# Gate and up weights of experts 3 and 4 requested in quarters, and expert 1's gate and up products ahead of the first down product

**Trace summary.** How to read it: one execution, slowest core, us unless ns; L and a number is a source line. 1 busy time by engine, 2 the same in 40 slices (tenths; PEclk the granted TensorE clock), 3 DMA queues, 4 the chain that set the end, 5 groups by cost and what they waited for, 6 DMA issues and landing times.

```text
span 1483.3 us, 14991 instructions
## 1 busy us (share of the span) xinstructions
PE 1316.1 (89%) x5832; PEld 591.3 (40%) x5832; DVE 328.7 (22%) x1087; ACT 259.6 (18%) x569; POOL 120.2 (8%) x167
## 2 busy tenths in 40 slices
PE   9999999989998898898885998889989899899882
PEld 6656544533333333332223775533323333233220
DVE  0154225531111111111004222532111111111004
ACT  1123340021111111111113000112111111111113
POOL 3101020101000100000001000100100000000001
PEclk9999899899999999999997999889998999999996
DMA  9840634949999999999998444359999999999983
GB/s 220 215 171 21 175 106 156 400 183 422 418 422 421 419 422 419 422 419 418 422 365 298 159 171 172 125 209 387 421 417 423 420 420 421 419 421 421 419 332 99
DMA packets 94941, 474.30 MB, mean 320 GB/s; under 512 B 16147, under 2 KB 21827, under 8 KB 78484
## 3 DMA queue, kind: packets, MB, share of 16 engines
q1 hardware_dynamic: 82700, 456.65, 76.6%
q0 software_dynamic: 11104, 13.80, 3.6%
q10 hardware_dynamic: 1064, 2.86, 0.6%
HBM read 474.85 MB, written 22.52 MB: 335 GB/s over the span
## 4 chain that ended last, share of the span: by engine, by line
PE 40%; DMA 37%; SPq 8%; issue 7%; DVE 4%; POOL 2%; ACT 1%; ACTq 0%; POOLq 0%; DVEq 0%
DMA mem<-w_exp_up 35%; PE bank L1595 9%; PE bank L1592 7%; SPq L406 7%; PE bank L1717 6%; PE bank L1473 4%; PE bank L1607 4%; PE bank L1271 2%; ACT mem L648 1%; PE bank L1436 1%; PE bank L1299 1%; DVE mem L1221 1%; DMA mem<-y_rows 1%; PE bank L1543 1%; DMA mem<-w_attn_in 1%
## 5 line engine op out<-in xcount | busy, mean ns | idle before, releaser
L1595 PE MATMUL bank<-mem 128*64 128x512 f32 x1024 | 496.5, 642 | 86.0 <-DMA mem<-w_exp_up 86.0
L1592 PE MATMUL bank<-mem 128*64 128x512 f32 x1024 | 506.1, 644 | 2.9 <-ACT mem L648 2.9
L1595 PEld LDWEIGHTS bank<-mem 128*64 128x64 f32 x1024 | 145.1, 147 | 347.0 <-issue 217.2
L648 ACT COPY mem<-bank 64x512 f32<-64x512 f32 (+7 forms) x351 | 169.5, 503 | 566.9 <-PE bank L1607 194.5
L1607 PE MATMUL bank<-mem 128*64 128x512 f32 x1024 | 242.0, 605 | 2.1 <-DVE mem L1193 2.1
L1188 DVE TENSOR_TENSOR mem<-mem,bank 64x512 f32<-64x512 f32 x64 | 44.3, 692 | 608.7 <-ACT mem L651 608.7
L1592 PEld LDWEIGHTS bank<-mem 128*64 128x64 f32 x1024 | 141.4, 147 | 73.6 <-issue 65.2
L651 ACT ACTIVATE mem<-bank 64x512 f32<-64x512 f32 x64 | 37.7, 589 | 586.5 <-PE bank L1595 586.5
L1271 PE MATMUL bank<-mem 128*128 128x128 f32 (+4 forms) x790 | 114.2, 273 | 21.0 <-DVE mem L961 4.0
L1271 PEld LDWEIGHTS bank<-mem 128*128 128x128 f32 (+4 forms) x790 | 82.3, 158 | 119.2 <-issue 95.4
L1607 PEld LDWEIGHTS bank<-mem 128*64 128x64 f32 x1024 | 70.6, 138 | 122.2 <-issue 115.8
(11 more groups left out here) (189 smaller groups left out, 664.6 us busy)
## 6 DMA issues: line engine op xcount, KB each, us to landing
mem<-w_exp_gate SPq DMA_DIRECT2D x64, 2048.0 KB, 32.6
mem<-w_exp_up SPq DMA_DIRECT2D x64, 2048.0 KB, 31.3
mem<-w_exp_down SPq DMA_DIRECT2D x64, 2048.0 KB, 35.3
mem<-w_conv_in SPq DMA_DIRECT2D x6, 2048.0 KB, 19.1
mem<-w_attn_in SPq DMA_DIRECT2D x5, 2048.0 KB, 16.1
mem<-w_attn_out SPq DMA_DIRECT2D x1, 4096.0 KB, 16.3
mem<-cache_k_a SPq DMA_DIRECT2D x16, 256.0 KB, 2.6
mem<-y_rows SPq DMA_DIRECT2D x8, 512.0 KB, 6.3
```

What stands on the lines that cost most here:

```text
L648: return nc.scalar.copy(out, in_)
L1592: mm(out[0:CAP, :], x[:, c, :], wg[:, c, :], start=c == 0, stop=c == DC - 1)
L1595: last = mm(out[CAP:2 * CAP, :], x[:, c, :], wu[:, c, :], start=c == 0, stop=c == DC - 1)
```

**Starting point.**

| what | value |
|---|---|
| time, median of 3 runs | 1483.11 us (1478.77 to 1485.48) |
| profiled execution: its own time / its span | 1484.94 us / 1483.3 us |
| TensorE matmul busy | 1316.1 us, 89% of the span |
| bytes moved by DMA | 474.30 MB, mean 320 GB/s |
| weight queue (q1) | 82700 packets, 456.65 MB |
| DMA GB/s in the slices of the first layer's experts, from the tenth slice on | 183 422 418 422 421 419 422 419 422 419 418 422 365 |
| the same of the second layer's, from the twenty-seventh slice on | 209 387 421 417 423 420 420 421 419 421 421 419 332 |
| chain that ended last | PE 40%, DMA 37% (w_exp_up alone 35%), the weight requests of L406 7% |

**Computes.**

```python
for layer in range(DEPTH):
    ...                                   # token mixer, then layer_norm
    hdn = jax.nn.silu(xb @ w_gate[e]) * (xb @ w_up[e])   # 1024 -> 512, per expert e
    return hdn @ w_down[e]                               # 512 -> 1024
    ...                                   # weighted by the gates, added up, layer_norm
```

**Change tried.** Experts 3 and 4 of either layer get their gate and up weights in four parts of two chunks each. The first three parts are each requested when expert 0 (or 1) has used the same chunks of its own weights in that slot, counted by a new semaphore, `gu_part`; the last part waits for `gu_psum` as before. The gate and up products of expert 1 are issued right after those of expert 0; transposes of expert 0's hidden rows and its down product follow. A semaphore of the bias table (`rb_zero`) is merged into another (`rb_set`), with the same order of work.

```diff
+    def gate_up_loads(layer, i, u):
+        loads = [(l, e) for l in range(layer + 1) for e in range(NE if l < layer else 6 * i + u + 1)
+                 if slot_of(l, e) == slot_of(layer, u)]
+        return 16 * sum(PARTS if e in IN_PARTS else 1 for l, e in loads)
...
+    PARTS, IN_PARTS = 4, (3, 4)
+    PC = DC // PARTS
...
         def load_gate_up(layer, e):
+            if e in IN_PARTS:
+                for part in range(PARTS):
+                    if part < PARTS - 1:
+                        sp.wait_ge(gu_part, (PARTS - 1) * (len(IN_PARTS) * layer + e - 3) + part + 1)
+                    else:
+                        sp.wait_ge(gu_psum, NE * layer + e - 2)
+                    cs = slice(PC * part, PC * (part + 1))
+                    sp.dma_start(WG[k][:, cs, :], t["w_exp_gate"][layer, e].rearrange("(p c) f -> p c f", c=DC)[:, cs, :]).then_inc(ld_wg[k], 16)
+                    sp.dma_start(WU[k][:, cs, :], t["w_exp_up"][layer, e].rearrange("(p c) f -> p c f", c=DC)[:, cs, :]).then_inc(ld_wu[k], 16)
+                return
             if e >= 3:
                 sp.wait_ge(gu_psum, NE * layer + e - 2)
...
                     last = mm(out[CAP:2 * CAP, :], x[:, c, :], wu[:, c, :], start=c == 0, stop=c == DC - 1)
+                    if part_done is not None and c % PC == PC - 1 and c < DC - 1:
+                        last.then_inc(part_done, 1)
...
-            def step(i, u, before):
+            def step(i, u):
...
                 if e % 2 == 0 and e // 2 + 2 < NPAIR:
                     find_rows(e // 2 + 2)
+                if e == 1:
+                    hidden_turned(0, 0)
                 if e % 2 == 1 and e // 2 + 1 < NPAIR:
                     gathered(e // 2 + 1)
-                if before is not None:
-                    output(*before)
+                if e > 0:
+                    output((e - 1) // 6, (e - 1) % 6)
+                    hidden_turned(i, u)
...
-            step(0, 0, None)
-            output(0, 0)
-            for e in range(1, NE):
-                step(e // 6, e % 6, ((e - 1) // 6, (e - 1) % 6) if e > 1 else None)
+            for e in range(NE):
+                step(e // 6, e % 6)
             output(NE // 6, NE % 6 - 1)
```

More of the change, by code:

```diff
@@ L238, in build_in @@
     dve_own = sem("dve_own")
-    rb_zero, rb_set, tab_psum, tab_sb = (sem(n) for n in ("rb_zero", "rb_set", "tab_psum", "tab_sb"))
+    rb_set, tab_psum, tab_sb = (sem(n) for n in ("rb_set", "tab_psum", "tab_sb"))
     xT_psum, xT_evac, proj_psum, proj_evac = (sem(n) for n in ("xT_psum", "xT_evac", "proj_psum", "proj_evac"))
@@ L258, in build_in @@
     ld_wd = [sem(f"ld_wd{k}") for k in range(3)]
+    gu_part = sem("gu_part")
     oh_slot, oh_half, oh_ready, ix_psum, ix_ready, xg_T, xg_evac, gu_psum, silu_done, h_done, ht_T, ht_evac, dn_psum, y_evac = (
@@ L651, in silu @@
             return nc.scalar.activation(out, in_, ACT.Silu)
-        act.wait_ge(rb_zero, 1)
+        act.wait_ge(rb_set, 3)
         act.dma_start(RB[0:32, 0:16], t["rel_bias"]).then_inc(ld_rb, 16)
@@ L904, in _ @@
         dve.wait_ge(rb_set, 2)
-        V_.memset(RB[32:33, :], NEG).then_inc(rb_zero, 1)
+        V_.memset(RB[32:33, :], NEG).then_inc(rb_set, 1)
         def evac_ktok(g):
@@ L1587, in chunk, with gate_up @@
                 return x.rearrange("n (p c) -> n p c", c=DC)[:, :, c]
-            def gate_up(x, wg, wu, out, up_ready=None):
+            def gate_up(x, wg, wu, out, up_ready=None, part_done=None):
                 for c in range(DC):
@@ L1638, in step, with hidden_turned @@
                 wait(pe, h_done, E - 1)
-                pe.wait_ge(ld_wg[s], slot_loads(layer, i, u))
+                pe.wait_ge(ld_wg[s], gate_up_loads(layer, i, u))
                 gate_up(XGT[v][:, :, CAP * k:CAP * k + CAP], WG[s], WU[s], bank[2 + k],
-                        (ld_wu[s], slot_loads(layer, i, u))).then_inc(gu_psum, 1)
+                        (ld_wu[s], gate_up_loads(layer, i, u)), gu_part if e + 3 in IN_PARTS else None).then_inc(gu_psum, 1)
                 if e % 2 == 0 and e // 2 + 2 < NPAIR:
                     find_rows(e // 2 + 2)
+                if e == 1:
+                    hidden_turned(0, 0)
                 if e % 2 == 1 and e // 2 + 1 < NPAIR:
                     gathered(e // 2 + 1)
-                if before is not None:
-                    output(*before)
+                if e > 0:
+                    output((e - 1) // 6, (e - 1) % 6)
+                    hidden_turned(i, u)
+            def hidden_turned(i, u):
+                E, k = base + number(i, u), u % 2
                 pe.wait_ge(h_done, E + 1)
```

**Forecast.** The experts were taken as bound by weight transfers at 420 GB/s, with idle time only at each layer's start: 5.3 + 3 - 0.3 = 8 us per layer, 16 in two, 1483 - 16 = 1467 us, 8 times in 10 between 1460 and 1474.

**Outcome.** New time over old: 0.9928, so faster.

| | before | after |
|---|---|---|
| time, median of 7 runs each | 1483.65 us (1478.77 to 1486.42) | 1472.34 us (1469.69 to 1476.85) |
| profiled execution: its own time / span | 1484.94 / 1483.3 us | 1474.97 / 1473.2 us |
| first product of expert 0, first / second layer | 308.02 / 980.86 us | 308.56 / 976.80 us |

The ratio after to before is 0.9928, with a 95% interval of 0.9908 to 0.9949: 10.7 us faster by that ratio, between 7.6 and 13.6; the two medians lie 11.3 us apart. The forecast was 16, and the new time lies inside the forecast's range of 1460 to 1474 us, near its upper end.

The account below looks back on a forecast made before the run.

Parts of the forecast that it names:

- First gap: Start of each layer's experts, 310 to 315 us: idle until expert 3's weights are requested; asking in quarters gains 5.3 us.
- Second gap: 325 to 330 us, share 0.47: expert 4's request waits for expert 1's products; issuing those earlier gains some 3 us.
- a new gap at expert 5: Expert 5's request, near 336.5 us, comes about when expert 3's down has landed: at most 1 us, 0.3 in the sum.
- The tails behind the last weights only shift.: End of each layer's experts: the work behind the last weights only shifts, so two layers give 16 us.
- The way to slower: 32 quarter transfers of both layers don't overlap, each paying near 0.9 us: 28 us against 16 gained, 1495 us; slower 0.03.

**Why the forecast of 16 us was right in kind and too large.**

The main cause of the outcome, 10.7 us of gain, is that the weight queue fills earlier. The experts of both layers move their weights at 420 GB/s without a pause, before and after, from 345 to 700 us for one. Only two gaps at each layer's start were idle: the first while expert 3's gate and up weights were not yet requested, the second while expert 4's were not. In the first 38 us of a layer's experts 10.3 MB of weights moved in the four unchanged layers that were traced and 13.4 to 13.6 MB in the four changed ones: 3.2 MB more, 7.6 us at 420 GB/s. With gathered rows, some of which also come earlier, all queues moved 10.5 to 10.6 and 13.9 to 14.0 MB. The layer's last up weights landed 448.8 to 449.4 us after its first product in the changed layers and 456.2 to 456.5 us in the unchanged ones: 7.2 us per layer, where the forecast had 8.

- **First gap.** The forecast took 5.3 us for expert 3's weights being requested in quarters as the buffer comes free. The request came as forecast, 1.98 instead of 7.13 us after the first product, 5.15 us earlier. The weights did not gain as much. With the new order kept on TensorE, asking early in quarters instead of late and whole brought the last weights in 3.7 and 3.1 us earlier; with the old order kept it was 2.9 and 3.5. So this term was worth about 3.3 us.
- **Why 3.3 and not 5.3.** The sum counted a quarter as if it moved like a whole transfer, and an earlier request as if all its bytes came earlier by as much. Splitting has a price: with all four quarters requested together at the time at which the whole transfers are asked for, in the same order on TensorE, the last weights landed 0.6 and 0.8 us later than with whole transfers, 0.7 us per layer. The same quarters in the same order, their first one requested 5.15 us earlier, brought the last weights in 4.3 and 3.8 us earlier, 4.0 on average. 4.0 less 0.7 is the 3.3. Where the other 1.1 us of the 5.15 went isn't shown. Part of it may be that the engines were not full while the first quarters came: from 6 to 8 us after the first product their share was 0.79, the rate 260 GB/s.
- **Second gap.** The forecast took 3 us for expert 1's products going first, less 0.3 for a new gap at expert 5. With that order alone the last weights landed 3.8 and 4.0 us earlier, 3.9 on average, so this term was too small. No gap opened at expert 5: from 335 to 340 us the rate was 431 GB/s. What the forecast left out is that TensorE's clock fell just there in the kernel before, which made expert 0's down product 1.8 us longer and held expert 4's request back by about as much: it came 21.80 us after the first product, and 20.10 in a layer of the same order in which the clock stayed up.
- **Both together.** The quarters alone brought the last weights in 3.2 us earlier on average, the order alone 3.9. That makes 7.1, beside 7.2 for the whole: the halves add. That the forecast's 8 came so near is partly luck, since 2 us too much in the first term met 1.2 us too little in the second.
- **"The tails behind the last weights only shift."** Nearly. From the first product to the load of the summed rows the changed layers took 471.0 and 472.2 us in the whole change and 470.9 and 471.5 us in the kernels with one changed layer, the four unchanged ones 477.8 to 478.6: on average 471.4 and 478.2, so 6.8 of the 7.2 us are kept, 13.6 in two layers.
- **What stays open.** The whole change measured 10.7 us (7.6 to 13.6), either layer's alone 6.1 and 6.5, 12.6 in sum. The interval just reaches 13.6, so the remaining 1 to 3 us may be the spread of the runs, but that isn't shown. The parts that the change doesn't touch vary by that much: the start of the first layer's experts came between 303.7 and 309.1 us and the stage between the layers took 193.9 to 197.8 us in eight executions. In the trace after these two were 0.5 and 2.6 us longer than in the trace before, which leaves 10.1 of 13.2 us in that pair; with the first layer changed alone the stage took 195.0 us. Whether a small part of the loss is steady, in the stage between the layers or elsewhere, wasn't settled. The merged semaphore of the bias table had no run of its own; the first layer's experts began at 306.1 to 309.1 us with it and at 303.7 and 308.0 us without, so no gain of it shows.
- **The way to slower** was that quarters would run one by one and each pay near 0.9 us at its start, 28 us in all (the row behind it, 0.19 of 5 us empty from 315 us and the request at 315.15 us, gives 0.8 rather than 0.9). It did not come: from 320 to 330 us, while quarters were queued and moving, the engines were full at 408 to 415 GB/s, and the price of the splitting was 1.4 us for both layers.
- **Is the lead given back later?** Hardly. With 3.67 MB of expert 16's weights left out of either layer, 8.7 us of transfers, the kernel before became 17.1 us faster (12.5 to 21.7), against 17.5 worked out for a lead that is kept whole and 10 to 13 for one that is given back in part. The interval alone leaves the top of the latter; in the trace 8.1 us of the 8.7 were left at the end of the first layer's experts, so little was given back.

The Trainium skill, DMA: Bandwidth & Descriptors (Bandwidth), advises transfers of at least 1 MiB for three quarters of the peak, beside a table of transfers issued from GpSimd. The quarters here are issued by SyncE, have 0.52 MB each and moved at 408 to 415 GB/s while several stood in the queue, 97 to 99% of the steady 420, so for queued transfers the measurement decides here; what a quarter reaches by itself no run here shows. The same page (Rules for kernel authors) advises issuing a transfer early and waiting for it late, so that its fixed setup is hidden. The trace agrees as to the early issue: with the first quarter requested 5.15 us earlier, 2.20 instead of 0.52 MB had come 10 us after the first product; how much of that is setup was not measured.

**What to carry to other kernels.**

Where a queue of transfers is full for hundreds of microseconds, read when it fills and not how busy the engines are: 3.2 MB more of weights in the first 38 us, 7.6 us of transfers, were worth 7.2 us at the last weights and 6.8 us at the end of a layer's experts here. The way to find such time is to list each request beside the product that frees its buffer; freeing a buffer in parts, and letting a product that frees one go ahead of one that does not, were two separate gains here, and they added. A request that goes out earlier doesn't bring all its bytes earlier by as much: 5.15 us at the request were 4.0 us at the last weights, and 3.3 with the price of the splitting taken off. When a forecast is a sum over two places, leave room for the parts that are not touched: here they moved by 3.9 and 5.4 us between executions, where the effect was 10.7.

**What the runs showed of the hardware.**

- A quarter of a weight matrix lies in runs of 4 KB per partition, a whole one in runs of 16 KB. At the same share of the engines' time the split transfers moved 3% less (11.65 MB in 2903 packets against 11.99 MB in 1196).
- TensorE's clock fell in seven of the eight traced starts of a layer with the old order. After expert 0's products TensorE waited for the hidden rows, 0.66 us and then 0.52 us in the kernel before; its granted clock in the two stretches of 2 us that follow, from 318.02 us on, was 0.60 and 0.55 of full speed, that is partly at 1.2 instead of 2.4 GHz; over the first 38 us it was 0.96. In the eighth, of the kernel with expert 16's weights left out, it stayed at 1.00 with the same wait. With expert 1's products in place of that wait it was 1.00 over the same stretch in all eight traced starts, the four of the whole change among them. The kernel with the second layer alone changed shows both cases in one execution (us, busy times, clock, DMA share, GB/s; the first window is the unchanged layer):

```profile
306.42:344.42 38.00, 36.09 (x170) 13.55 (x172) 5.93 (x19) 9.11 (x13) 2.42 (x3) 0.96 0.70 278
979.39:1017.39 38.00, 38.00 (x188) 14.37 (x190) 5.93 (x19) 9.22 (x13) 2.99 (x3) 1.00 0.93 367
```

- What the fall cost stands in the chain: expert 0's down product (start, length) in the second layer of the kernel before, then of the changed one, 1.8 us shorter:

```profile
990.40 5.35 PE bank L1607 x16
```

```profile
993.23 3.58 PE bank L1628 x16
```
